# A hybrid decoder block on one core: state-space inputs and outputs regrouped by DMA, latent norm statistics on token partitions, VectorE's parameter chain reordered

### Which function is being tuned?

```python
proj = _rmsnorm(x, mix_norm_pre) @ w_in          # c_q 384, c_kv 256, k_r 32, u 512, gates 2048
q   = (_rmsnorm(c_q, q_norm) @ w_uq) ...         # latent norms over 384 and 256 channels
ckv = _rmsnorm(c_kv, kv_norm)
k_nope, v, k_rope = ckv @ w_uk, ckv @ w_uv, rope(k_r)
# S5 state space layer, 32 groups of 16 channels, 64 complex states each
a = exp(lam * dt);  bb = (a - 1) / lam * b
s_t = a * s_{t-1} + bb @ u_t                     # scan over the 512 tokens
y   = gelu(Re(c @ s) + d * u);  y = y * sigmoid(y @ w_glu + b_glu)
merged = gates[0] * (attn @ w_branch_attn) + gates[1] * (y @ w_branch_ssm)
x = x + _rmsnorm(merged @ w_out, ...)            # then a gated ConvFFN with its own norms
```

### What does the change do?

1. **u.** ScalarE copies each u tile in one operation (128 x 512) into a staging tile `u_st`, VectorE takes the low part in one operation. When all four are split, ScalarE issues 16 DMAs from SBUF to SBUF, each 32 partitions with 8 runs of 128 elements, that put both parts where `state_inputs` reads them (`u_moved`). `u_st` lies where `ab` and part of `ca` are written later, so VectorE waits for `u_moved` ahead of `ab`.
2. **y.** ScalarE copies an output tile as it is into `y_rows` (`copy_rows`) for tiles 0 to 2. SyncE moves the three tiles together by 16 DMAs into `y_perm`, ahead of the rotary keys, and ScalarE's gelu reads from there with the token order restored (`y_moved`). Tile 3 is unfolded as before.
3. **Latent statistics.** The sums of squares are taken with the tokens on partitions: the squares are the stationary operand and one column of ones the moving one, eight products of 128 x 1. Mean, root and reciprocal are 128 x 8. ScalarE makes eight diagonal matrices from them, TensorE spreads these over the partitions (ones times diagonal, eight products), and VectorE's c_raw products read the factors from PSUM.
4. **Order.** VectorE: whole-tile splits of u ahead of the parameter chain, and the angles of the first tile too; the sums of c_sq and the key rotation between `ab` and `ca`; the norm steps between those of `ca`; `add_skip` of tile 0 behind c_raw. The zeros are filled by GpSimd at its start. TensorE: one gate tile ahead of the sums and one behind; `own_tokens` of tile 0 behind its `state_inputs`. ScalarE: the rotations of tile 0 early, `round_outputs` of tile 0 after cn_hi.

The core of the diff:

```diff
@@ scalar @@
             for j in range(NU):
                 act.wait_ge(chunks_multiplied, END[("u", j)])
-                for s in range(SUB):
-                    for q in range(PPT):
-                        act.activation(u_hi[HALF * s:HALF * (s + 1), j, q, :],
-                                       ps[HALF * q:HALF * (q + 1), j, s::SUB], ACT.Copy).then_inc(u_rounded, 1)
+                act.activation(u_st[:, 0, j, :, :], ps[:, j, :].rearrange("p (n s) -> p s n", s=SUB), ACT.Copy).then_inc(u_rounded, 1)
...
+            rotations(0)
...
+            act.wait_ge(u_split, NU)
+            for s in range(SUB):
+                for q in range(PPT):
+                    act.dma_start(u_hl[HALF * s:HALF * (s + 1), :, :, q, :].bitcast(F32),
+                                  u_st[HALF * q:HALF * (q + 1), :, :, s, :].bitcast(F32)).then_inc(u_moved, 16)
...
+            def copy_rows(it):
+                act.wait_ge(y_summed, it + 1)
+                act.activation(y_rows[:, it, :, :], ps[:, 5, :].rearrange("p (q n) -> p q n", q=PPT), ACT.Copy).then_inc(y_done, 1)
...
+            act.wait_ge(c_ms, 1)
+            act.activation(c_stat[:, 1, :], c_stat[:, 0, :], ACT.Sqrt).then_inc(c_rms, 1)
+            act.wait_ge(c_inverse, 1)
+            for b in range(2):
+                for t in range(TT):
+                    n = b * TT + t
+                    act.activation(c_diag[:, b, t, :], ident[:, :], ACT.Copy, scale=c_stat[:, 2, n:n + 1]).then_inc(c_diagonal, 1)
...
-            act.wait_ge(y_done, SUB * PPT * (NU - 1))
+            act.wait_ge(y_moved, 16 * SUB * PPT)
             for j in range(NU - 1):
-                act.activation(y_f[j][:, :], y_f[j][:, :], ACT.Gelu_apprx_tanh).then_inc(y_activated, 1)
+                act.activation(y_f[j][:, :], y_perm[:, j, :, :].rearrange("p s n -> p n s"), ACT.Gelu_apprx_tanh).then_inc(y_activated, 1)
@@ sync @@
+            def outputs_by_channel():
+                sp.wait_ge(y_done, NU - 1)
+                sp.wait_ge(y_summed, NU - 1)
+                for s in range(SUB):
+                    for q in range(PPT):
+                        sp.dma_start(y_perm[HALF * q:HALF * (q + 1), :, s, :], y_rows[HALF * s:HALF * (s + 1), :, q, :]
+                                     ).then_inc(y_moved, 16)
@@ gpsimd, ahead of the first weight chunk @@
+            for z in (ba_blk[:, :, :, :, :], ca_blk[:, :, :, :, :], kn_hi[:, :, :, :].bitcast(F32), kn_lo[:, :, :, :].bitcast(F32),
+                      s_hi[:, :, :, 0:1].bitcast(F32), s_lo[:, :, :, 0:1].bitcast(F32)):
+                pool.memset(z, 0.0).then_inc(zeros_ready, 1)
@@ tensor @@
-            gate_tiles(2)
+            gate_tiles(1)
...
-            for b, bank in enumerate((5, 0)):
-                last = pe.matmul(ps[:, bank, :], ones[:, :], c_sq[:, (0, KQ)[b], :], start=True, stop=True)
+            for b in range(2):
+                for t in range(TT):
+                    last = pe.matmul(ps[:, 0, b * TT + t:b * TT + t + 1], c_sq[:, (0, KQ)[b], t * P:(t + 1) * P], ones[:, 0:1],
+                                     start=True, stop=True, skip_group_check=True)
             last.then_inc(c_totals, 1)
+            gate_tiles(1)
+            pe.wait_ge(u_split, 3)
+            pe.wait_ge(c_diagonal, 2 * TT)
+            for b, bank in enumerate((2, 5)):
+                for t in range(TT):
+                    last = pe.matmul(ps[:, bank, t * P:(t + 1) * P], ones[:, :], c_diag[:, b, t, :], start=True, stop=True,
+                                     skip_group_check=True)
+            last.then_inc(c_spread, 1)
...
             turn_inputs(0)
-            own_tokens(0)
             gate_tiles(GATES_FIRST - 2)
             state_inputs(0)
+            own_tokens(0)
@@ vector @@
+            split_u(0)
...
+            split_u(1)
+            angles(0, 0)
+            angles(0, 1)
+            split_u(2)
...
+            split_u(3)
...
             dve.wait_ge(bc_landed, 32)
+            dve.wait_ge(u_moved, 16 * SUB * PPT)
```

146 lines of the change are left out of this document (73 added, 73 removed).

### Where does the old version spend its time?

One profiled execution on the slowest core, in us unless ns is written; L12 is line 12 of the kernel. 1 busy time (PEld: TensorE's weight loads), 2 busy tenths in 40 slices (PEclk: granted clock), 3 DMA queues, 4 the chain that ended last, 5 costly groups with the idle time before them and its releaser, 6 DMA issues.

```text
span 871.9 us, 11494 instructions
## 1 busy us (share of the span) xinstructions
PE 767.0 (88%) x3450; PEld 635.6 (73%) x3450; DVE 462.9 (53%) x767; ACT 280.4 (32%) x570; POOL 565.6 (65%) x727
## 2 busy tenths in 40 slices
PE   2993948898898989789999399999999999999995
PEld 2782826687876777668777388888888888888884
DVE  6899998888874665755501723333333334211115
ACT  4172316368565454541102411111111112111113
POOL 5572876368254244258866677777777778798881
PEclk9896968787778999989999599999999999999998
DMA  7131111001035123016332133333333333343322
GB/s 262 49 97 49 48 49 48 25 25 48 25 73 133 37 64 94 27 60 229 97 85 73 44 101 97 97 96 96 96 96 96 96 96 96 85 108 96 96 73 96
DMA packets 37823, 73.22 MB, mean 84 GB/s; under 512 B 4512, under 2 KB 4768, under 8 KB 37792
## 3 DMA queue, kind: packets, MB, share of 16 engines
q1 hardware_dynamic: 36064, 66.54, 26.5%
q10 hardware_dynamic: 1728, 6.29, 2.0%
HBM read 67.57 MB, written 2.10 MB: 80 GB/s over the span
## 4 chain that ended last, share of the span: by engine, by line
PE 67%; DVE 22%; ACT 4%; issue 4%; POOL 1%; DMA 1%; SPq 1%; POOLq 0%; DVEq 0%; ACTq 0%
PE ps L518 22%; PE ps L520 21%; PE ps L519 21%; DVE u_lo L1431 2%; DVE bt L1325 1%; DVE pT_lo L1646 1%; DVE small L1266 1%; PE ps L632 1%; DVE small L1325 1%; DVE xn L1702 1%; DVE small L1269 1%; DVE r_bc L1548 1%; ACT y_f L1054 1%; DVE prob L1659 1%; DVE small L1263 1%
## 5 line engine op out<-in xcount | busy, mean ns | idle before, releaser
L472 POOL TENSOR_TENSOR w_lo<-raw,w_hi 128x512 fp32r<-128x512 f32 x230 | 320.3, 1393 | 19.2
L518 PE MATMUL ps<-xT_hi,w_hi 128*128 128x512 f32 x560 | 229.1, 409 | 21.0 <-DVE u_lo L1431 14.3
L469 POOL TENSOR_TENSOR w_hi<-raw,ones 128x1 fp32r<-128x1 f32 x230 | 60.0, 261 | 254.1 <-PE ps L520 237.0
L519 PE MATMUL ps<-xT_lo,w_hi 128*128 128x512 f32 x560 | 223.9, 400 | 0.0
L520 PE MATMUL ps<-xT_hi,w_lo 128*128 128x512 f32 x560 | 223.3, 399 | 0.0
L470 POOL TENSOR_SCALAR w_hi<-raw 128x511 fp32r<-128x511 f32 x230 | 153.4, 667 | 0.1
L518 PEld LDWEIGHTS ps<-xT_hi,w_hi 128*128 128x128 f32 x560 | 109.5, 196 | 44.6 <-DVE u_lo L1431 14.7
L520 PEld LDWEIGHTS ps<-xT_hi,w_lo 128*128 128x128 f32 x560 | 108.8, 194 | 23.7
L519 PEld LDWEIGHTS ps<-xT_lo,w_hi 128*128 128x128 f32 x560 | 109.5, 195 | 21.5
L1721 DVE SCALAR_TENSOR_TENSOR conv<-ps,vec,conv 128x511 f32<-128x511 f32 x44 | 33.0, 749 | 144.1 <-ACT conv L1217 144.1
L1217 ACT ACTIVATE conv<-ps,vec 128x512 f32<-128x512 f32 x44 | 34.3, 781 | 195.6 <-PE ps L520 195.6
(11 more groups left out here) (260 smaller groups left out, 1318.3 us busy)
## 6 DMA issues: line engine op xcount, KB each, us to landing
raw<-in_w_stream_dram SPq DMA_DIRECT2D x230, 256.0 KB, 2.6
x_in<-in_x_dram ACTq DMA_DIRECT2D x4, 512.0 KB, 8.7
q_hl<-qr_hl SPq DMA_DIRECT2D x16, 128.0 KB, 2.3
x<-in_x_dram ACTq DMA_DIRECT2D x4, 512.0 KB, 4.8
out_dram<-x SPq DMA_DIRECT2D x4, 512.0 KB, 2.6
k_hl<-kr_hl SPq DMA_DIRECT2D x4, 256.0 KB, 4.1
g_mix_pre<-in_norms_dram ACTq DMA_DIRECT2D x1, 512.0 KB, 6.1
bc_in<-in_ssm_bc_dram SPq DMA_DIRECT2D x1, 512.0 KB, 10.4
```

The costliest lines, as they stand in the source:

```text
L469: pool.tensor_tensor(w_hi[:, s, 0:1], raw[:, s, 0:1], ones[:, 0:1], ALU.mult)
L472: pool.tensor_tensor(w_lo[:, s, :], raw[:, s, :], w_hi[:, s, :].bitcast(F32), ALU.subtract).then_inc(weights_split, 1)
L518: pe.matmul(o, wh, xh, start=start, stop=False, skip_group_check=True)
L519: pe.matmul(o, wh, xl, start=False, stop=False, skip_group_check=True)
```

### How long did it take before?

| | us |
|---|---|
| Median of 3 runs | 871.37 |
| Lowest and highest run | 867.49 and 872.58 |
| Span of the profiled execution | 871.9 |
| PE busy in it | 767.0 (88%) |
| DVE busy | 462.9 (53%) |
| ACT busy | 280.4 (32%) |
| POOL busy | 565.6 (65%) |

### Did it help?

The kernel now needs 2.3% less time.

The changed kernel takes **850.26 us** (median of 4 runs, 850.04 to 852.77) against 871.26 us for the kernel before in the same comparison (867.49 to 872.58): a ratio of 0.9768, 95% interval 0.9737 to 0.9799. The forecast was 847.5 us in a range of 839 to 861. The profiled spans are 848.7 us after and 871.9 us before, so span against span the sum was 1.2 us short. The sum came out because several of its terms were wrong in opposite directions, one of them by luck, and that is what the rest of the document is about.

A forecast was written before the change was run, and what follows sets the result against it. TensorE was taken to bound the kernel, with stretches waiting for VectorE. From the profiled 871.9 us, minus 22.6 ahead of the loop, minus 2.8 in it, plus 1.0 at its end, gave 847.5 us; 8-in-10 range 839 to 861.

The forecast's parts named there:

- Zeros at nothing: At GpSimd's start: six zero fills ahead of its first weight tile, priced at zero because GpSimd has idle time there.
- Angles ahead of the chain: VectorE before the parameter chain: eight angle operations take 5.0 us plus 1.2 beside GpSimd's splits; chain starts at 56.9.
- u transfers: 16 SBUF-to-SBUF DMAs before ab: 65 ns per 512-byte packet, landing at 84, VectorE waits 1.8 us.
- Rival (1): u transfers late: 90 to 120 ns a packet, landing at 94 to 102, wait 12 to 20 us, 858 to 867; chance 0.12.
- (2): VectorE's wait ahead of ab makes the kernel slower: about 162 ns a packet or more, 876 us and up; chance 0.05.
- ab: VectorE after the u wait: six operations take 8.6 us, 83.2 to 91.8; sums of squares then 4.5, to 96.3.
- Statistics: TensorE after the sums: one-column products 2.5 us, gate tile 1 7.9 us, 3 us standing before the spread at 109.8.
- From the spread to the loop: TensorE from 109.8: spread, transposes, gate tile 2, state inputs and own tokens to 124.5; loop begins at 124.8.
- In the loop: State-tile loop: one y copy replaces each of three unfoldings, VectorE waits less for ba_hi, gain 2.8 us.
- At its end: Loop's end: y transfers on SyncE's queue make ScalarE wait some 3.5 us before the gelus; loss 1.0, between 0 and 5.
- Rival (3): Cover moves to GpSimd, whose operations meet VectorE's more often: 24 operations by 0.3 us, 855 us; chance 0.10 for 853 to 858.
- rival (5): Transfers at the page's line rate: no u wait, short y landing, 845.7 or 841 us; within the 0.66 for 839 to 853.

The follow-up runs named there:

- The run without the meeting: Changed kernel with GpSimd's six zero fills moved behind its first four weight splits: 849.9 us, ratio 0.9749.
- angles late: Changed kernel with tile 0's eight angle operations moved behind ca on VectorE and ScalarE's sines behind ba_hi: 850.1 us, ratio 0.9747.
- The undone y part: Changed kernel with tiles 0 to 2 of y unfolded by ScalarE in 16 pieces again, without y transfers: 853.2 us, ratio 0.9792.
- the seven other kernels with y on SyncE: Variants of the changed kernel (u, statistics, angles, zeros, idle products, three moves without and with products) whose y transfers SyncE issues: ratios 0.9714 to 0.9889.

### Why was the prediction right, and where it was not?

The range held, and the sign and the largest term with it. By the steps:

- **Zeros at nothing: wrong.** I asked only when GpSimd's weights are first used (25 us) and not who else works while it fills. The fills stretched VectorE's first small operations; the first split of u began at 43.4 and not at 39.75. The run without the meeting has that split at 39.67 and the loop 2.9 us earlier.
- **Angles ahead of the chain: mis-sized.** 5.0 + 1.2 us were forecast and 9.5 measured, single operations at 1.15 to 1.67 us instead of 0.69. With the item above the chain began at 63.3 and not 56.9. Its length, 24.5 us, was right. That the angles stand ahead of the chain costs 2.1 us at the loop and nothing that the timing shows (angles late).
- **u transfers: right in kind, too dear.** 49 ns a packet for 65, no wait for 1.8 us; a landing within 85 us, as said. The 146 ns of the packet rule were far off; the 37 of the byte rule were 12 too low, and the 59 that the line through two packet sizes gives were 10 too high. In the run with the angles late the same transfers, issued from 52.7, are done when ab begins at 78.2. Rivals (1) and (2) thus never came near. Rival (1) has a small error in its sum: at 120 ns a packet the steps shown end at 100 us and not at 102.
- **ab: mis-sized.** 8.6 us forecast, 10.4 measured, 7.2 beside an idle GpSimd. The sums of squares took 3.0 us for 4.5: their row of before had a busy GpSimd beside it, and here it runs out of work at 99.4. TensorE's wait ended at 101.3, 5.0 us later than forecast, and was 12.6 us for 8.9.
- **Statistics.** One-column products 3.6 us for 2.5, wait for the diagonals 1.2 for 3, gate tile 1 from 104.9 to 112.4, 7.6 for 7.9.
- **From the spread to the loop: too slow a clock.** 14.7 us forecast with half of the clock's cost, 12.9 measured, since the granted clock is 1.00 from 110 us on. So the loop began at 126.8, 2.0 us late instead of 5.0: gain 20.6 for 22.6.
- **In the loop: 2.8 forecast.** Up to the states the loop takes 101.0 us for 101.4 before. The undone y part says that 1.2 us of the copy's saving arrive. The sign I was to find, no wait for ba_hi over 1.5 us, failed: 3.2 and 2.2 us. I had put the transposes 1 to 2 us ahead of the old start of ba_hi; in the new order they are what ba_hi waits for, 11.7 us in three places.
- **At its end: 1.0 lost.** Nothing was lost in the profiled execution: from states to scores 24.4 us for 25.2 before. I had ScalarE wait some 3.5 us for y. It waited for nothing here, and 3.0 to 4.2 us in the seven other kernels with y on SyncE. So the step had the right wait, and that it came out better is luck as far as the traces show. What I had not asked is what sets the start of the transfers: the weight loads ahead of them in SyncE's queue, and through them, most likely, TensorE's clock in the output products of tile 2.

Span against span: the loop's beginning came 2.0 us short and the loop itself 2.3; from the states to the scores 0.9 us were won where 1.0 was to be lost, and behind the scores another 1.2 (597.8 us before, 596.6 after), for which the runs give no cause. That leaves the 1.2 us by which the sum missed.

Rival (3), GpSimd meeting VectorE, took place: 2.9 us by the zeros, 3.3 on the angles and 1.8 on ab are 8.0 us, more than the 7.2 at which I had priced it. It didn't decide, because the u wait, the sums of squares and the clock from 110 us on gave most of it back. Of rival (5), the 4.5 us of additions can't be found in the sum as it stands: 1.2 on the angles and 0.4 on ab are named. Of the signs named, the two waits of TensorE missed their bounds (12.6 us for 6 to 10, 1.2 for 2 to 4), and the loop's beginning, the landing of u and that of y met theirs. So the forecast was closer than its steps deserve. The largest misses up to the loop have one cause: **the prices of the angles and of ab came from rows in which GpSimd was idle for most of the time, for places in which it isn't.** A busy GpSimd alone doesn't give the size, though: before, the first pair of ca took 2.36 us with GpSimd busy for 2.23 of 2.30.

The Trainium skill, "DMA: Bandwidth & Descriptors", section "Specifications", has line rate from 512 bytes on and about 27 GiB/s an engine; estimated from that figure, a packet of 512 bytes would take 18 ns. The traces of this case say otherwise: 49 ns, about 10 GB/s an engine. The rule in the same page of the Trainium skill, section "Rules for kernel authors", that transfers under 64 KB pay mostly overhead, agrees with the y transfers in this sense: sixteen of 48 KB took 10.4 us to issue and landed 2.0 us after their issue began in the median, so that issuing set their time. No run shows where the bound lies: the u transfers, of 128 KB, took 0.64 us each to issue, against 0.60.

### What carries over to other kernels?

Add up the busy time of the engine that the others wait for, from the start to the point where the next stage begins, and price a change by what it takes out of that sum: shortening TensorE's longest wait behind the first tokens (12.6 us for c_sq) by 10 us was worth 2.1 us, while 3 us of GpSimd's fills beside small VectorE operations made the first weight tile 2.0 to 3.4 us later.

When work is moved onto a queue, ask what stands ahead of it there. Behind SyncE's weight loads the y transfers came too late by 3.0 to 4.2 us in seven kernels of eight. On the queue of the engine that idles where their data get ready that wait was gone. And a missing wait in one trace is a fact of one execution: hold it against the traces of the variants before building on it.

Try the cheap counter-move before believing in a clock, and ask what it tests: filling the waits lifted the clock from 0.83 to 0.93 over the loop and moved its length by 0.9 us, but the output products of tile 2, with whose clock the wait for y goes, it left at 5.9 us.

### What did the runs show of the hardware that I had not expected?

- SBUF to SBUF, 512-byte packets: 49 ns each in the mean, with a DMA share of up to 1.20 while the weight stream kept its pace and TensorE its 24 matmuls in 5 us.
- Operations of 128x16 on VectorE beside GpSimd's fills: 1.87 us for three against 0.59. Operations of 128x512 beside weight splits: 1.15 to 1.67 us against 0.69 for those that read both inputs from SBUF. The splits of u, which read one from PSUM, took 0.67 to 0.69 beside the same weight splits.
- A gelu of 128x512 that reads its input permuted: 1.1 us (3.12 for three), against 0.56 read in place (1.67 for three in the run with y unfolded); it gives back part of what the transfers save.
- Eight products with a single column, 16 matmul records, took 3.57 us at clock 0.50, almost the 3.78 us of two products with 512 columns at the same clock. TensorE's weight loads were busy for all of it (3.50 of 3.50 us): few columns save little where the weights change every time. In the run with the angles late, at a granted clock of 0.77, the same records took 2.44 us.
